# Own-row products of 144 and 146 columns with split conv taps, in a hybrid conv and stick-breaking attention layer on eight cores

### What does this kernel compute?

```
B, C, h, z_c, q, k, v, z_s, g_c, g_s = split(rmsnorm(x) @ w_in + b_in)
y_c = silu(z_c) * (B * causal_depthwise_conv3(C * h))
A[t,s] = beta[t,s] * prod_{s<j<t} (1 - beta[t,j]),  beta = sigmoid(q.k / sqrt(d)),  s < t
y_s = silu(z_s) * sum_s A[t,s] v_s
y   = x + (sigmoid(g_c) * (y_c W_co) + sigmoid(g_s) * (y_s W_so)) @ w_o
```

### Which lines change?

The two repeated sample columns go. The own rows become [2 earlier, 128 own, 16 samples], 146 columns for C and h, 144 for the other blocks. `u` keeps 148 columns, with the two stored conv inputs between the own rows and the samples, so that the second operation on u writes to a place other than its source columns. As the taps' outputs are now packed to 144 columns while `u` has the gap of two, each tap is two operations, one of 128 and one of 16 columns. Both go out behind one wait, and the next tap waits for both.

```
-OW = OWN + HALO + DS
+OW = OWN + DS
 XO = HALO + OW
-SAMP = OWN + HALO
+UW = HALO + OWN + HALO + DS
...
-                    for cols, done in ((slice(0, HALO + OWN), u_ok), (slice(HALO + SAMP, XO), block_out(("h", i)))):
-                        dve.scalar_tensor_tensor(out=u[:, i, cols], in0=bank[:, cols], scalar=bias_of("h", i),
+                    ends = slice(0, HALO + OWN), slice(HALO + OWN, XO)
+                    places = slice(0, HALO + OWN), slice(UW - DS, UW)
+                    for cols, place, done in zip(ends, places, (u_ok, block_out(("h", i)))):
+                        dve.scalar_tensor_tensor(out=u[:, i, place], in0=bank[:, cols], scalar=bias_of("h", i),
                                                  in1=c_sb[:, cols], op0=ALU.add, op1=ALU.mult).then_inc(done, 1)
...
                     for r in range(TAPS):
-                        src, wr = u[:, i, r:r + OW], conv_w[:, i, r:r + 1]
-                        if r == 0:
-                            dve.tensor_scalar(tap[:, 0:OW], src, wr, None, ALU.mult).then_inc(tap_ok, 1)
-                        else:
-                            dve.wait_ge(tap_ok, TAPS * i + r)
-                            dve.scalar_tensor_tensor(out=tap[:, 0:OW], in0=src, scalar=wr, in1=tap[:, 0:OW],
-                                                     op0=ALU.mult, op1=ALU.add).then_inc(tap_ok, 1)
+                        wr = conv_w[:, i, r:r + 1]
+                        if r:
+                            dve.wait_ge(tap_ok, 2 * (TAPS * i + r))
+                        for a, e, first in ((0, OWN, r), (OWN, OW, UW - DS - HALO + r)):
+                            src = u[:, i, first:first + e - a]
+                            if r == 0:
+                                dve.tensor_scalar(tap[:, a:e], src, wr, None, ALU.mult).then_inc(tap_ok, 1)
+                            else:
+                                dve.scalar_tensor_tensor(out=tap[:, a:e], in0=src, scalar=wr, in1=tap[:, a:e],
+                                                         op0=ALU.mult, op1=ALU.add).then_inc(tap_ok, 1)
...
-                    dve.wait_ge(tap_ok, TAPS * (i + 1))
+                    dve.wait_ge(tap_ok, 2 * TAPS * (i + 1))
...
-        narrow = np.concatenate([earlier[-HALO:], own, x_sample[c][:HALO], x_sample[c]])
+        narrow = np.concatenate([earlier[-HALO:], own, x_sample[c]])
```

More of the change, by code:

```diff
@@ L189, in build @@
         xr, xo = sb("own_x", [P, KC, XO]), sb("own_x_normed", [P, KC, XO])
-        u, us = sb("conv_in", [P, KC, XO]), sb("last_conv_in", [P, KC, 2 * HALO])
+        u, us = sb("conv_in", [P, KC, UW]), sb("last_conv_in", [P, KC, 2 * HALO])
         yc, zs, qn = sb("y_conv", [P, KC, OW]), sb("silu_z_then_y_s", [P, KC, OW]), sb("q_then_m", [P, KC, OW])
@@ L676, in _ @@
                     act.wait_ge(own_x_in[half], 16)
-                    act.activation(u[:, ks, :], xr[:, ks, :], ACT.Square).then_inc(own_sq, 1)
+                    act.activation(u[:, ks, 0:XO], xr[:, ks, :], ACT.Square).then_inc(own_sq, 1)
                 group_full(act, "own_x")
@@ L907, in _ @@
                     dve.wait_ge(own_sq, half + 1)
-                    dve.tensor_reduce(part[:, :], u[:, ks, :].rearrange("p k c -> p c k"), mybir.AxisListType.X,
+                    dve.tensor_reduce(part[:, :], u[:, ks, 0:XO].rearrange("p k c -> p c k"), mybir.AxisListType.X,
                                       ALU.add).then_inc(own_sum, 1)
@@ L1002, in _ @@
                 dve.tensor_copy(us[:, :, 0:HALO], u[:, :, OWN:OWN + HALO]).then_inc(last_u, 1)
-                dve.tensor_copy(us[:, :, HALO:2 * HALO], u[:, :, XO - HALO:XO]).then_inc(last_u, 1)
+                dve.tensor_copy(us[:, :, HALO:2 * HALO], u[:, :, UW - HALO:UW]).then_inc(last_u, 1)
                 def scale(n, key, out_, counted):
@@ L1118, in take_samples @@
                     turned = group(key)[:, 0:P].rearrange("p (j q) -> p j q", q=QROWS)[:, :, DS:QROWS]
-                    dve.tensor_tensor(zs[:, heads, SAMP:OW], turned, zs[:, heads, SAMP:OW], ALU.mult).then_inc(group_out(key), 1)
+                    dve.tensor_tensor(zs[:, heads, OWN:OW], turned, zs[:, heads, OWN:OW], ALU.mult).then_inc(group_out(key), 1)
                 scale_keys(0)
@@ L1228 @@
     y_prompt = np.concatenate([rows(o["y"])[:OWN] for o in out])[None]
-    y_sample = np.stack([rows(o["y"])[SAMP:] for o in out])
+    y_sample = np.stack([rows(o["y"])[OWN:] for o in out])
     k_meta, v_meta = out[-1]["k_small"].transpose(2, 1, 0)[DS:], out[-1]["v_small"][DS:]
```

### What does the profiler show before the change?

How to read it: one execution, slowest core, us unless ns; L and a number is a source line. 1 busy time by engine, 2 the same in 40 slices (tenths; PEclk the granted TensorE clock), 3 DMA queues, 4 the chain that set the end, 5 groups by cost and what they waited for, 6 DMA issues and landing times.

```text
span 441.9 us, 7578 instructions; the slowest of 8 cores (439.5 to 441.9 us)
## 1 busy us (share of the span) xinstructions
PE 427.3 (97%) x3118; PEld 419.7 (95%) x3118; DVE 243.5 (55%) x446; ACT 174.3 (39%) x292; POOL 7.4 (2%) x32
## 2 busy tenths in 40 slices
PE   2989999999999999999999999999999999999997
PEld 2988999989999999999999999999999999998997
DVE  2535542896745656576475485556548447462321
ACT  2133247434544633632644453473245345231000
POOL 4000000000000000000000000000000000000000
DMA  7999999976107006203402613630821261156971
GB/s 199 321 317 332 327 325 316 309 198 190 49 7 217 27 7 152 93 7 90 155 7 46 200 47 96 194 104 3 191 106 50 59 191 49 50 174 199 296 246 35
DMA packets 21538, 66.14 MB, mean 150 GB/s; under 512 B 2528, under 2 KB 5856, under 8 KB 21504
## 3 DMA queue, kind: packets, MB, share of 16 engines
q1 hardware_dynamic: 21504, 65.66, 48.4%
HBM read 63.72 MB, written 1.93 MB: 149 GB/s over the span
## 4 chain that ended last, share of the span: by engine, by line
PE 91%; DMA 4%; SPq 1%; DVE 1%; issue 1%; ACT 0%; DVEq 0%; ACTq 0%
PE own_bank L434 36%; PE group L496 14%; PE group L497 14%; PE group L498 14%; DMA w_ring<-in_w_B 4%; PE own_bank L551 4%; PE group L517 4%; SPq L335 1%; PE group L537 1%; PE group L538 1%; PE group L509 1%; PE group L539 1%; PE group L508 1%; PE group L597 0%; PE group L569 0%
## 5 line engine op out<-in xcount | busy, mean ns | idle before, releaser
L434 PE MATMUL own_bank<-own_x_normed,w_ring 128*128 128x146 f32 (+1 forms) x992 | 128.8, 289 | 3.1 <-DMA w_ring<-in_w_B 1.3
L434 PEld LDWEIGHTS own_bank<-own_x_normed,w_ring 128*128 128x128 f32 x992 | 125.4, 190 | 4.2 <-issue 2.3
L496 PE MATMUL group<-x_hi,w_kv_hi 128*128 128x352 f32 x384 | 124.5, 324 | 0.0
L498 PE MATMUL group<-x_hi,w_kv_lo 128*128 128x352 f32 x384 | 123.1, 321 | 0.0
L497 PE MATMUL group<-x_lo,w_kv_hi 128*128 128x352 f32 x384 | 123.1, 321 | 0.0
L496 PEld LDWEIGHTS group<-x_hi,w_kv_hi 128*128 128x128 f32 x384 | 72.1, 188 | 0.5 <-issue 0.4
L497 PEld LDWEIGHTS group<-x_lo,w_kv_hi 128*128 128x128 f32 x384 | 72.2, 188 | 0.0
L498 PEld LDWEIGHTS group<-x_hi,w_kv_lo 128*128 128x128 f32 x384 | 72.0, 187 | 0.0
L1010 DVE TENSOR_TENSOR k<-group,x_rstd 128x352 f32<-128x352 f32 x24 | 12.5, 523 | 45.6 <-PE group L498 45.6
L762 ACT ACTIVATE k_squared<-k,constants 128x352 f32<-128x352 f32 x24 | 14.1, 590 | 56.4 <-DVE k L1010 56.4
L772 ACT ACTIVATE v_turned<-v_turned,constants 128x352 f32<-128x352 f32 x24 | 13.3, 584 | 56.5 <-DVE v_turned L1010 56.5
(11 more groups left out here) (142 smaller groups left out, 516.8 us busy)
## 6 DMA issues: line engine op xcount, KB each, us to landing
x<-in_x SPq DMA_DIRECT2D x8, 528.0 KB, 11.7
w_ring<-in_w_C SPq DMA_DIRECT2D x8, 512.0 KB, 11.3
w_ring<-in_w_h SPq DMA_DIRECT2D x8, 512.0 KB, 11.5
w_ring<-in_w_B SPq DMA_DIRECT2D x8, 512.0 KB, 11.7
w_ring<-in_w_z_c SPq DMA_DIRECT2D x8, 512.0 KB, 11.9
w_ring<-in_w_q SPq DMA_DIRECT2D x8, 512.0 KB, 10.9
w_ring<-in_w_k SPq DMA_DIRECT2D x8, 512.0 KB, 6.2
w_ring<-in_w_v SPq DMA_DIRECT2D x8, 512.0 KB, 7.9
```

The costliest lines, as they stand in the source:

```text
L434: mm = pe.matmul(o, raw(key)[:, k * P:(k + 1) * P], r, start=k == 0, stop=k == KC - 1)
L496: pe.matmul(o, wh[:, m % 2, k, :], xh[:, k, cols], start=k == 0, stop=False)
L498: mm = pe.matmul(o, wl[:, m % 2, k, :], xh[:, k, cols], start=False, stop=k == KC - 1)
```

### How long did it take before?

| | |
|---|---|
| median of 3 runs | 443.82 us (443.8 to 444.96) |
| the profiled execution, its own time | 443.72 us |
| its span, slowest core (core 1) | 441.9 us; the other cores 439.5 to 441.3 |
| PE, PEld busy | 427.3 us (97%), 419.7 us (95%) |
| DVE, ACT, POOL busy | 243.5 us (55%), 174.3 us (39%), 7.4 us (2%) |
| granted TensorE clock | 1.0 on core 1 |
| DMA | 66.14 MB, mean 150 GB/s |

### Did it help?

About level: a run takes 0.34% less time than it did.

Over 12 executions of each kernel the median is 442.89 us for the changed kernel and 444.39 us for the kernel before. The ratio is 0.9966, with a 95% interval from 0.9954 to 0.9979, which is 1.5 us (0.9 to 2.0) less. The forecast was 442.6 us, or 1.2 us less, with 0.57 on "the same" and 0.38 on "faster by over 0.3%". The measured 0.34% lies just past that line, and its interval (0.21 to 0.46%) on both sides of it. In the profiled execution the own time is 442.95 us and the span 441.1 us on the slowest core, again core 1.

What follows compares the result with a forecast made beforehand. PE was taken to bound the kernel from K0 on, with differing limits ahead of it, DVE just before K0. Terms -0.03 - 0.03 - 0.54 + 0.64 - 1.23 = -1.2 us took 443.82 to 442.6 us, range 441.8 to 443.4.

Steps and rivals of the forecast that it cites:

- the same: Outcome class for the whole kernel: a change under 0.3% (1.3 us), hardly told from none; chance 0.57.
- The spacing at 144 columns: Gapless PE stretches: two columns fewer save 1.6 ns per own-row instruction, giving 122.8 ns each.
- The upper bound: Most that two columns could save per instruction: 1.67 ns, from two cycles a column at 2.4 GHz.
- The lower bound: Least that two columns could save per instruction: 1.41 ns, from 12.7 ns for 18 columns.
- the 128-column row: Profile row of 18 instructions at 128 columns, 111.7 ns each, set against 124.4 ns at 146 columns.
- The stages that give nothing: Blocks up to 42.87 us, behind late loads and a DVE/ACT chain: almost nothing, two terms of -0.03 us.
- the loads landed elsewhere: Sign of a wrong prediction: a load landing elsewhere in the first 40 us would move everything behind it.
- DMA-paced: Rival up to 85 us: faster PE only meets its loads sooner, losing 0.54 us; 443.2 us, chance 0.08.
- The taps: Split conv taps on DVE: 0.12 us per tap, uncovered only in groups 6 and 7; K0 moves +0.64 us.
- The gap in front of C(7): PE's wait between h(6) and K0: expected to grow from 0.60 to about 1.0 us.
- K0 to the end: From K0 on, PE-bound: 768 narrower instructions at 1.6 ns save 1.23 us, bounds -1.08 and -1.28.
- The sum: Whole kernel: -0.03 - 0.03 - 0.54 + 0.64 - 1.23 = -1.2 us, giving 442.6 us.

Runs made afterwards that it cites:

- late_128: Kernel before with own-row blocks from K0 on cut to 128 columns, sample rows not computed; one execution, 334.10 us from K0 to end.
- late_96: Kernel before with own-row blocks from K0 on cut to 96 columns; one execution, 458.99 us, four cores at clock 0.93.
- e1: Kernel before, widths kept, with each conv tap split into operations of 130 and 16 columns; ratio 1.0022 to the kernel before.
- e3: Changed kernel with whole taps in groups 6 and 7 only, product with B closing the gap into a new tile; ratio 0.9977 to kernel before.
- late_144: Kernel before with only the own-row blocks from K0 on cut to 144 columns, last two sample rows not computed; ratio 0.9967 to kernel before.
- e5: Changed kernel with whole taps in all groups, product with B written in place, no new tile; ratio 0.9975 to kernel before, wide interval.
- e7: Whole-tap kernel in place (e5) with each group's first tap made by ScalarE instead of VectorE; ratio 0.9970 to the kernel before.
- e6: Changed kernel plus one unused tile of 576 bytes per partition, nothing else changed; ratio 0.9991 to the kernel before, on another chip.

### Why was the prediction right, and where its terms were off?

**The spacing at 144 columns.** Forecast 1.6 ns off per instruction, with bounds of 1.41 and 1.67. Ahead of K0 it was 1.6 (30.12 to 29.74 us over 240), behind it 1.9 to 2.1 (5.97 to 5.88 over 48, 31.92 to 31.38 over 256). The upper bound was too low. The lower bound came from the 128-column row, and that row lies on the floor that late_128 and late_96 found, so it isn't the price of 18 columns. The mechanism was right and one of its two rows wasn't what I took it for.

**The stages that give nothing.** The chain of ACT and DVE still sets the stall before 43 us on every core, and on core 1 late loads still stand ahead of it. But one sign that the prediction named for being wrong did show: the loads landed elsewhere. Core 1's first wait on a weight load ends at 27.09 us instead of 25.30, another of 0.68 us ends at 35.95, and the stall ends 0.36 us later than before. On the mean of the eight cores it ends 0.08 us earlier, which fits scatter. That the early blocks give nothing was read from core 1 alone. On cores without a late load the blocks are shorter there too (16 instructions take 1.99 to 2.01 us before, 1.96 to 1.99 changed). Over all runs, such cores need 31.3 us from the first own-row instruction to the end of the stall with the wide blocks and 31.2 with the narrow ones, with a spread of 0.4 to 0.5; some 0.3 us of gain can be neither shown nor excluded. From the stall to u of h(6) seven of the eight cores went from 42.13 to 41.62 us, so "DMA-paced" fell; core 3 alone met a late load there (0.43 us) and took 42.31 us.

**The taps.** Forecast 0.36 us a group, 0.39 measured. L967's successor ended 0.74 us later against u, forecast 0.68. The forecast let K0 start 0.15 us behind it, taken from another wait, and set out from the 99.87 us of the chain. The timeline of the kernel before has K0 at 99.78 us, 0.10 behind L967, and the changed kernel has 0.09. So by the timeline K0 moved by 0.73 us. By the chain it moved by 0.63 against the end of h(6), which meets the forecast of 0.64 only because the chain's start is 0.09 us late. The gap in front of C(7) is 1.04 us (about 1.0), that in front of K0 0.35 (some 0.4). e1 shows the cost by itself, e3 its place. The 58 cycles of fixed latency at 0.96 GHz that the Trainium skill gives an operation ("VectorE: DVE Perf Modes", section on the fixed extra latency of SBUF-source operations) made an estimate of 0.06 us for one more operation; the 0.13 seen is twice that.

**K0 to the end.** Forecast -1.23, bounds -1.08 to -1.28. Measured -1.07 on the mean of the cores, -1.34 in late_144. This sum came out near by two errors that offset, which is luck: the products saved more, on core 1 0.9 us in the heads and 0.54 at the end, 1.4 together, and the key and value matmuls, which the change doesn't touch, took 0.4 us more (on core 1 184.05 to 184.48 us for the 16 blocks), in steps of 0.14 in single blocks. The prediction has no such term. The change also moved the tiles behind the own rows by up to 480 bytes. With the old places the matmuls take 183.9 to 184.1 us on the eight cores of the kernel before and of e1, and 184.0 to 184.2 on seven cores of late_144 (184.55 on the eighth); with the new ones 184.1 to 184.7, in e5 and e7 as well. So neither the split taps nor the narrow late blocks bring the 0.4 us, and the layout is the likely cause. e6 shows that a layout can do it; the narrow kernel with its tiles moved back was not run.

**The sum.** The two stretches of the table and the 0.50 us ahead of them make -0.84 us on the mean of the cores, and the profiled pair shows -0.77. The timed ratio says -1.5, with -0.9 as the near end of its interval. Forecast: -1.2, for the same stretches -1.13. So the forecast total lies nearer to the timed one than the measured parts do, and in that it was lucky. The scatter before 43 us, with what the narrower blocks may give there, is large enough for the difference; that it is the cause isn't shown.

### What carries over to other kernels?

In this kernel a narrower moving operand paid where TensorE ran without a gap, and only down to a floor, which 128 columns had already met; find that width with a run below it before taking two widths for a slope. Price the cost of the same edit at the places where another engine is the bound: of 24 extra operations, the 18 in six groups cost nothing that the rows show and the 6 in the two groups in front of K0 cost 0.73 us. Taking work off the other engine there gave 1.34 us, against some 1.8 from all narrower products (0.50 ahead of K0, 1.34 behind it in late_144). When a variant gains where it should and the time doesn't follow, compare untouched blocks between the two traces, and undo the shift of addresses before looking for another cause.

### What was not expected of the hardware?

A tile of 576 bytes that nobody reads or writes made 352-column fp32r matmuls 2 ns (1%) slower in some of the key blocks, 0.6 us from K0 to the end. And own-row instructions with their own weights took 111.7 ns at 128 columns and 111.6 at 96, where 144 columns took 122.6.
